# Delta-rule scan: strict products on four quarters of TensorE, two banks and four copies; a key turn in another bank

**Profile.** One profiled execution on the slowest core, in us unless ns is written; L12 is line 12 of the kernel. 1 busy time (PEld: TensorE's weight loads), 2 busy tenths in 40 slices (PEclk: granted clock), 3 DMA queues, 4 the chain that ended last, 5 costly groups with the idle time before them and its releaser, 6 DMA issues. The chain is left out here.

```text
span 2491.8 us, 51784 instructions
## 1 busy us (share of the span) xinstructions
PE 2327.2 (93%) x22580; PEld 1441.3 (58%) x22580; DVE 1405.3 (56%) x2260; ACT 812.6 (33%) x1533; POOL 250.4 (10%) x284
## 2 busy tenths in 40 slices
PE   6999999999999978989988998999998999999698
PEld 4444456666544447878884453444785675756343
DVE  3220345553357667777774454554594877788414
ACT  4121222225454744444442222110102445454301
POOL 0000000000012221111221103231100000000100
PEclk8999999999989989999999998999999999999899
DMA  8100122222056654333315422111231101000313
GB/s 327 59 19 7 46 73 75 66 75 66 21 151 178 163 142 110 103 88 94 92 47 199 145 81 75 47 47 34 85 118 67 36 20 30 23 18 11 144 61 116
DMA packets 132206, 209.21 MB, mean 84 GB/s; under 512 B 15709, under 2 KB 95197, under 8 KB 128398
## 3 DMA queue, kind: packets, MB, share of 16 engines
q1 hardware_dynamic: 118574, 156.07, 20.2%
q0 software_dynamic: 13408, 49.84, 7.0%
HBM read 155.34 MB, written 50.53 MB: 83 GB/s over the span
## 5 line engine op out<-in xcount | busy, mean ns | idle before, releaser
L736 PE MATMUL psum<-arena,shared 128*128 128x512 f32 (+1 forms) x864 | 329.1, 525 | 1.5 <-PEq L223 1.5
L2834 PE MATMUL psum<-arena,second_shared 128*128 128x512 f32 (+1 forms) x640 | 281.8, 566 | 11.1 <-PEq L3608 6.4
L736 PEld LDWEIGHTS psum<-arena,shared 128*128 128x128 f32 x864 | 157.2, 191 | 109.0 <-issue 102.0
L2834 PEld LDWEIGHTS psum<-arena,second_shared 128*128 128x128 f32 x640 | 111.9, 194 | 76.1 <-issue 70.8
L1238 PE MATMUL psum<-shared,arena 128*128 128x512 f32 x320 | 149.8, 617 | 0.0
L2236 PE MATMUL psum<-shared,fin_mix 128*128 128x512 f32 x320 | 143.4, 601 | 3.0 <-POOL fin_mix L2369 3.0
L1891 ACT COPY r_half<-psum 128x512 f32<-128x512 f32 x100 | 58.7, 587 | 154.0 <-PE psum L1820 153.9
L3087 DVE COPY_PREDICATED g_pairs<-g_masks,psum 128x512 f32<-128x512 uint8 x128 | 93.2, 728 | 21.1 <-PE psum L2863 21.1
L2236 PEld LDWEIGHTS psum<-shared,fin_mix 128*128 128x128 f32 x320 | 59.8, 192 | 75.0 <-issue 71.5
L1238 PEld LDWEIGHTS psum<-shared,arena 128*128 128x128 f32 x320 | 60.2, 196 | 73.4 <-issue 72.9
L2044 DVE COPY_PREDICATED r_inv<-shared,psum 128x512 f32<-128x512 uint32 x100 | 73.5, 735 | 46.6 <-PE psum L1829 45.4
(11 more groups left out here) (443 smaller groups left out, 4305.4 us busy)
## 6 DMA issues: line engine op xcount, KB each, us to landing
arena<-scratch_operands SPq DMA_DIRECT2D x152, 128.0 KB, 2.6
shared<-in_l_w_in SPq DMA_DIRECT2D x22, 512.0 KB, 3.9
scratch_spill<-shared POOLq DMA_DIRECT2D x16, 640.0 KB, 3.2
second_shared<-in_l_w_in SPq DMA_DIRECT2D x20, 512.0 KB, 4.0
scratch_operands<-arena POOLq DMA_DIRECT2D x14, 640.0 KB, 8.2
scratch_operands<-arena POOLq DMA_DIRECT2D x28, 320.0 KB, 11.2
shared<-in_l_mod_w SPq DMA_DIRECT2D x8, 1024.0 KB, 10.1
t_matrix<-in_transform SPq DMA_DIRECT2D x8, 1024.0 KB, 4.8
```

What stands on the lines that cost most here:

```text
L736: last = nc.tensor.matmul(p.psum[:, FILL + f % BANKS, 0:width], weight[:, q % PIECES, k, :], hT[:, k, at:at + width], start=(k == 0), stop ...
L2834: last = nc.tensor.matmul(bank[:, 0:width], w[:, kk, :], hT[:, kk, first:first + width], start=(kk == 0), stop=(kk == KT - 1))
```

**Old kernel.**

- time, median of 3 runs: 2482.08 us (2479.66 to 2485.07)
- the profiled execution's own time: 2493.57 us
- span in its profile: 2491.8 us
- mean granted TensorE clock: 0.97
- TensorE busy: 2327.2 us (93%)
- VectorE busy: 1405.3 us (56%)
- ScalarE busy: 812.6 us (33%)
- GpSimd busy: 250.4 us (10%)

**Reference program.**

```python
def rwkv_scan(inputs, S):
    def step(S, xs):
        r, v, kk, w, k, a = xs
        sa = jnp.einsum('bhvk,bhk->bhv', S, -kk)
        S = S * w[:, :, None, :] + sa[..., None] * (kk * a)[:, :, None, :] + v[..., None] * k[:, :, None, :]
        return S, jnp.einsum('bhvk,bhk->bhv', S, r)
    ...
```

**Change tried.**

`strict_products` writes the product of pair `j`, head `q` to the half `j % 2` of the partitions and to a bank of its own for each `q`, so that it uses all four quarters of the array. `copy_strict` takes the result in four copies of 64 partitions and 128 columns where one copy of 128 partitions and 256 columns was. The second bank is bank 2, in which lane 0's keys were turned; these now go to bank 3, which the products use. The two lanes' keys are turned and copied in the opposite order, with the waits that go with it.

```diff
-        PAIR, KEYS, TURN, STRICT, CHAIN, OUT = 0, (2, 5), 3, 5, 6, 7
+        PAIR, KEYS, TURN, STRICT, CHAIN, OUT = 0, (3, 5), 3, (5, 2), 6, 7
...
         quarters = [(0, 0), (1, 1), (0, 1), (1, 0)]
+        four_at = lambda lane, jj: slice(four(lane, jj) * C, (four(lane, jj) + 1) * C)
         four = lambda lane, jj: lane * (J // 2) + jj
...
                     for j, q in both:
-                        last = nc.tensor.matmul(bank(STRICT)[part(q), at(lane, j)], queries(s)[part(q), j, q, :],
+                        last = nc.tensor.matmul(bank(STRICT[q])[part(j % 2), four_at(lane, j // 2)], queries(s)[part(q), j, q, :],
                                                 keys(s)[part(q), j, q, :], start=True, stop=True)
...
                 def turn_keys(b):
-                    for lane in range(2):
+                    for lane in (1, 0):
                         s = 2 * b + lane
-                        if lane == 0 and b:
-                            pe.wait_ge(keys_copied, 2 * b - 1)
                         if lane == 1:
                             pe.wait_ge(strict_read, min(2 * (b + 2), N))
+                        else:
+                            pe.wait_ge(products_read, min(4 * (b + 1) + 3, 2 * N))
...
                 def update(b, lane):
                     s = 2 * b + lane
-                    pe.wait_ge(keys_copied, s + 1)
+                    pe.wait_ge(keys_copied, 2 * (b + 1))
...
                 def copy_keys(b, lane):
-                    act.wait_ge(keys_turned, 2 * b + lane + 1)
+                    act.wait_ge(keys_turned, 2 * b + 2 - lane)
...
                 def copy_strict(b, lane):
...
-                    nc.scalar.copy(strict_t[:, b % 2, lane], narrow(bank(STRICT)[:, lane * HALF:(lane + 1) * HALF])).then_inc(strict_read, 1)
+                    for q, r in quarters:
+                        last = nc.scalar.copy(strict_t[part(q), b % 2, lane, r::2], narrow(bank(STRICT[q])[part(r), lane * HALF // 2:(lane + 1) * HALF // 2]))
+                    last.then_inc(strict_read, 1)
...
                     if before:
+                        copy_keys(b - 1, 1)
                         copy_keys(b - 1, 0)
-                        copy_keys(b - 1, 1)
...
+                copy_keys(B - 1, 1)
                 copy_keys(B - 1, 0)
-                copy_keys(B - 1, 1)
```

**After the run.** About level: a run takes 0.35% more time than it did.

| | kernel before | changed kernel |
|---|---|---|
| time, median of 10 runs each | 2484.28 us | 2493.75 us (2487.79 to 2501.36) |
| ratio to before | | 1.0035, 95% interval 1.0025 to 1.0044 |
| span of the profiled execution | 2491.8 us | 2489.2 us |

The change makes the kernel slower by 0.35%, about 8.7 us (0.0035 x 2484.28), with an interval of 6.2 to 10.9 us; the two medians lie 9.5 us apart. The two profiled executions stand the other way round, 2491.8 against 2489.2 us: single executions of one kernel differ by as much as the effect (2479.66 to 2488.56 us in the ten of the kernel before), so the time is read from the ten runs and the trace only for where the waits lie.

A forecast was written before the change was run, and what follows sets the result against it. A five-level chain per round (half product, its copy, upper product, VectorE's merge and transposes, next half product) was taken to set the pace. Loss 6 us less 1 us gave +5 us: 2487.5 us predicted, range 2480 to 2492.

The forecast's parts named there:

- 18 rounds x 0.33 us = 6 us, less 1 us: Sum over the scan: late level-four upper products cost 6 us, TensorE's gain returns 1 us, leaving +5 us.
- The place of the new waits: Level four: the second lane's strict copies directly ahead delay the half copy, so the upper product starts near 983.97, 0.39 late.
- Their number: Rounds hit at level four: about 18, as only 82 of 100 half copies waited for TensorE.
- The delay of the half copy: Level four on ScalarE: four pieces take 1.06 us in place of 0.37, so the half copy ends 0.69 us later.
- The delay of the upper product, 0.33 us a round: Level four on TensorE: upper product 0.39 us late behind the half copy, taken as 0.33 after some comes back.
- a strict product that leaves level three sooner: Level three: earlier strict product and copies of u recover some of the 0.39 us delay, leaving 0.33.
- The credit of 1 us for TensorE: Strict products give back about 0.25 us, but the half copy limits this to 0.04 a round, 1 us over 20 rounds.
- The way to the other side,: All 40 strict products save 0.25 us in full (10 us), late copy mostly hidden: 2476 us; faster by over 0.2%: 0.12.
- The moved key banks: Key turning in its new banks: banks are free long before their use, so the move costs nothing.

**Why the forecast of 2487.5 us had the place of the loss right and its size too small.**

The main cause of the measured loss: the strict product of the second lane is copied directly ahead of the half copy of level four in ScalarE's program. Cut into four pieces it takes 1.08 us instead of 0.37, the half copy comes late, and TensorE, which had been the later of the two, waits for it at the upper product in 13 of the 19 rounds in which the old state chain runs (4.3 us of idle time; none before). With the four copies alone in the old kernel the time rose by 6.5 us (3.7 to 9.2). With the whole change and only that set of copies moved behind the half copy and the copies of v, the time was that of the kernel before (ratio 1.0001, 0.9990 to 1.0011). The whole change costs 8.7 us (6.2 to 10.9).

The step that failed is the size of the sum, "18 rounds x 0.33 us = 6 us, less 1 us". It followed the late copy only as far as the upper product, and put nothing for the copies of v that stand behind it on ScalarE; and it took off a credit for TensorE of which the run without the four copies shows nothing (ratio 1.0000). Point by point:

- **The place of the new waits** was forecast right: the half copy of level four.
- **Their number was not.** The forecast took 18 rounds, because only 82 of 100 half copies had waited for TensorE. The timeline before has 16 of the other 18 at level four and two at level two. Of the 16, one is in the last round, which has no strict copy, and in two TensorE was later than even the late copy. That leaves the 13. A total of 18 waits of the upper product for the half copy does stand in the trace after, but five of them are in the first and the last round and have nothing to do with the late copy: the kernel with the copies moved has five as well (2.2 us). The agreement of the two numbers is chance.
- **The delay of the half copy was mis-sized.** The forecast moved it by 0.69 us, four estimated copies of 0.26 against one of 0.37. The length of a piece was right (0.261 us median), but the copies stand end to end, 1.08 us, and the half copy starts 0.03 us behind the last. The single copy of 128 partitions had overlapped the half copy by 0.10 us, so that only 0.27 of its 0.37 us counted. In the rounds read, the start moves from 0.27 to 1.11 us behind the strict copy's start: 0.84 us, not 0.69.
- **The delay of the upper product, 0.33 us a round, was nearly right, by luck.** From the end of the copies of u to the start of the level-four upper product, the 13 rounds that were hit took 1.49 us on average before and 1.86 us after: 0.37 us each, 4.9 us together, from one execution of each. The forecast worked from one round in which the half copy had ended only 0.40 us ahead of the upper product; in eight of the 13 it was 0.67 us or more. So a delay that was too small was set against a slack that was too small. It also took off 0.06 us for a strict product that leaves level three sooner, which no run shows by itself.
- **What stands behind the half copy was put at nothing.** The copies of v come 0.84 us late too, and the products that wait for them start 0.77 us behind the upper product instead of 0.62. In 12 of the 13 rounds they start 0.14 to 0.16 us behind the end of the copies of v. The half product of level five follows them, so a further 0.15 us is lost in each of the 12, 1.8 us together. With the 4.9 us that makes 6.7 us, an estimate from the two timelines; the upper product alone would give too little. No run separates this delay from the first.
- **The credit of 1 us for TensorE failed.** The forecast allowed a tenth of a microsecond from the end of the half copy to the upper product, and saw 0.04 us a round left for the faster strict product to bring home. The distance from the start of the copy to the upper product is 0.73 us before and after, of which the copy is 0.59: the hand-over takes 0.14 us, and the old strict product, begun at 969.79 and holding TensorE for 0.47 us, let it go by 970.26, before the upper product could start at 970.30. With the products on four quarters and a single copy, the ratio was 1.0000 (0.9989 to 1.0011). The strict product did become faster, 0.23 us against 0.47, as forecast; no gain from it can be measured.
- **The range of 2480 to 2492 us was missed by 1.75 us.** Two amounts made it. The kernel before had a median of 2484.28 us over ten runs, 2.2 us above the three runs that the forecast started from, and the change cost 8.7 us by the ratio (9.5 by the medians) where 5.4 had been taken. The sum of the forecast gives 2482.08 + 5 = 2487.1 us, and 2487.5 was said.
- **The way to the other side,** that the savings of all 40 strict products come home in full and give 10 us, did not happen; the run without the four copies excludes it. (2482 less 10 is 2472 us; the 2476 that was said leaves 4 us for other losses, without naming them.)
- **The moved key banks cost nothing,** as forecast: with the keys' part of the change alone the ratio was 0.9999 (0.9986 to 1.0011).

The Trainium skill, TensorEngine Tiling (Array Packing), section PSUM Bottleneck, says that tiling speeds up TensorE and not the evacuation of PSUM, so that the copy may become the bottleneck. The trace agrees in a narrow form: ScalarE is idle for two thirds of the span (busy 34%), and it is one copy at one place that ends last. The same page of the Trainium skill, section Gotcha 1: PSUM Pressure, says that different row tiles write to different banks. The change gives each half of the rows a bank of its own; the kernel before had both halves of the rows write to one bank, on different partitions, and its 16 records took 0.47 us. No run had four quarters in one bank.

What stays open: the four copies alone gave 6.5 us and the whole change 8.7, each beside its own runs of the kernel before (medians 2491.64 and 2484.28 us) and with an interval of more than 2 us either way. Whether the 2 us between them are real was not tried. Single traces can't settle it: in the scan, idle time of TensorE above 0.15 us for which the profile shows no releaser came to 32.6 us in the one profiled execution before and 28.4 us in the one after, a difference of half the effect.

**What to carry to other kernels.**

When a copy is split or lengthened, do not price it by the engine's load: look at what stands next in that engine's program and at whether its consumer was already waiting. Then look at what stands behind that, too, as it is late by the same amount. Here 26 us more ScalarE work cost nothing measurable where slack followed; one set of pieces a round, ahead of a copy that was needed 0.4 to 1.0 us after its end, cost the loss, and putting it behind that copy took the loss back. Count the rounds that a delay can hit level by level, not from one total of waits. A faster group of matmuls paid nothing measurable here. It pays only where TensorE is what the next step waits for: measure the distance from the rival input to the step, and if it does not change, the saving is worth nothing.

**What the runs showed of the hardware.**

- A ScalarE copy of 64 partitions and 128 columns out of PSUM took 0.261 us against 0.373 us for 128 partitions and 256 columns. Half the columns on half the partitions cost 70% of the time, and the four pieces that move the same data took 2.9 times as long (1.08 us). A copy of 64 partitions and 256 columns took 0.367 us: the partitions made almost no difference.
- Four such pieces ran end to end, and the next full copy began 0.03 us behind them; a copy of 128 partitions and 256 columns let the next one begin 0.10 us before its own recorded end. The shapes alone do not decide this: with the set moved, its first piece began 0.10 us before the recorded end of the 64x256 copy ahead of it, while behind the copies of u it had begun 0.02 us after the end of one. The Trainium skill, Advanced Engine Details and Errata, section The Read-Write Bubble, says that on ScalarE access latency is exposed between instructions and advises large tiles. The trace agrees in that a part of each copy does not shrink with it: 0.373 - 0.261 = 0.11 us is what 128 columns more cost, which leaves 0.15 us of the smaller copy that does not depend on columns (an estimate from these two durations).
- One copy out of two neighbouring banks, 128 columns of each, took 0.37 us, as long as one of 256 columns out of a single bank.
- Sixteen records of 64x64 products on four quarters and in two banks held TensorE for 0.23 us, on two quarters and in one bank for 0.47 us. No run separates the quarters from the banks.
- From the end of a ScalarE copy to the start of a matmul that waited for it, TensorE took 0.14 us, for the half copies and for the copies of v.
